# Routing of a mixture of experts: ranks in two products, totals and the largest count behind the token picks, slots counted from one

### What is the reference?

```python
def hierarchical_moe(h, w_grp, b_grp, w_exp, b_exp, w_gate, w_up, w_down):
    xt = h.reshape(-1, shp[-1])                                   # 256 tokens x 1024
    g_probs = softmax(xt @ w_grp + b_grp)                         # 4 groups
    g_val, g_idx = lax.top_k(g_probs, 1)
    e_logits = (xt @ w_exp + b_exp).reshape(-1, 4, 8)             # 8 experts a group
    e_probs = softmax(take_along_axis(e_logits, g_idx[:, :, None], axis=1)[:, 0])
    e_val, e_idx = lax.top_k(e_probs, 2)
    e_val = e_val / jnp.sum(e_val, axis=-1, keepdims=True)
    ...                                                           # combine: (tokens, 32 experts)
    for e in range(32):
        he = jax.nn.silu(xt @ w_gate[e]) * (xt @ w_up[e])         # 1024 -> 256
        y = y + combine[:, e:e + 1] * (he @ w_down[e])            # 256 -> 1024

# trunk, two layers: h = h + mixer; h = h + cross attention to 256 memory tokens; h = h + hierarchical_moe
# layer 0's mixer is a convolution module, layer 1's a multi-head latent attention
```

### What was edited?

- The ranks of both token tiles come from one product of 64 columns with `before`, and one more of 32 columns with `ones` that adds the first tile's totals to the second tile's ranks. Before, they took three products, with two for the totals in the same PSUM tile behind them, and VectorE waited for all five.
- The totals have a PSUM tile of their own, `tot`, in bank 3, filled after the ranks.
- Slots are counted from one: `slot_no` starts at 1, a token that isn't taken has slot 0, and the subtraction of one is gone.
- The largest count is taken by a new function `count_most`, after `pick_tokens` of the prologue; the copies that served only as waits are gone. VectorE waits for `routed` after its sweep, and not ahead of it.
- The two differences `gdiff` and `ediff`, which ScalarE exponentiates, come behind `taken`.
- TensorE waits, ahead of the first gate/up, until `tot` is freed.

```diff
@@ -323,6 +323,8 @@
         if l == 0:
             tiles.add("xv1_1_1", "act")
         tiles.add(f"rk{l}", "dve")
+        tiles.skip_to(3)
+        tiles.add(f"tot{l}", "dve")
         before_moe.append(dict(tiles.count, mid=0, ga_dve=0, ga_act=0))
         for o in ("filled", "dve", "act"):
             tiles.count[o] += in_a_sweep[o]
@@ -775,9 +777,9 @@
                                          base=0, pattern=[[1, P]], channel_multiplier=-1))
             step(nc.gpsimd.memset(mean_of[:, :], 1.0 / D))
             step(nc.gpsimd.memset(u_pad[:, :, 0:W - 1], 0.0))
-            step(nc.gpsimd.iota(slot_no_i[:, :], pattern=[[1, SLOTS]], base=0, channel_multiplier=0))
+            step(nc.gpsimd.iota(slot_no_i[:, :], pattern=[[1, SLOTS]], base=1, channel_multiplier=0))
             step(nc.gpsimd.tensor_copy(slot_no[:, :], slot_no_i[:, :]))
-            step(nc.gpsimd.tensor_scalar(desc[:, :], slot_no[:, 0:EG], -1.0, float(EG), ALU.mult, ALU.add))
+            step(nc.gpsimd.tensor_scalar(desc[:, :], slot_no[:, 0:EG], -1.0, float(EG + 1), ALU.mult, ALU.add))
 
             step(nc.gpsimd.memset(causal[:, :], 0.0))
             for c in (0, 2):
@@ -1311,31 +1313,31 @@
                 evac(ins, f"lg{l}")
                 wait_evac(dve, f"lg{l}")
                 first_of(logit[:, :, 0:G], gmax, G, group)
-                v.tensor_tensor(gdiff, logit[:, :, 0:G], over(gmax, G), ALU.subtract).then_inc(route_diff, 1)
-
                 step(v.tensor_tensor(masked, logit[:, :, G:].rearrange("p t (g e) -> p t g e", g=G),
                                      group.unsqueeze(3).to_broadcast([P, TT, G, EG]), ALU.mult))
                 step(v.tensor_reduce(out=mine, in_=masked.rearrange("p t g e -> p t e g"), axis=AX.X, op=ALU.add))
                 first_of(mine, m1, EG, first)
                 step(v.scalar_tensor_tensor(out=mine, in0=first, scalar=NEG, in1=mine, op0=ALU.mult, op1=ALU.add))
                 first_of(mine, m2, EG, second)
-                v.tensor_tensor(ediff, m2, m1, ALU.subtract).then_inc(route_diff, 1)
                 step(v.tensor_tensor(chosen, first, second, ALU.add))
                 v.tensor_tensor(taken, group.unsqueeze(3).to_broadcast([P, TT, G, EG]),
                                 chosen.unsqueeze(2).to_broadcast([P, TT, G, EG]), ALU.mult).then_inc(assigned, 1)
+                v.tensor_tensor(gdiff, logit[:, :, 0:G], over(gmax, G), ALU.subtract).then_inc(route_diff, 1)
+                v.tensor_tensor(ediff, m2, m1, ALU.subtract).then_inc(route_diff, 1)
 
                 dve.wait_ge(assigned, l + 1)
                 b = wait_filled(dve, f"rk{l}")
                 flat = taken.rearrange("p t g e -> p t (g e)")
-                step(v.scalar_tensor_tensor(out=slot, in0=b[:, 0:TT * E].rearrange("p (t n) -> p t n", t=TT), scalar=1.0,
-                                            in1=flat, op0=ALU.add, op1=ALU.mult))
-                step(v.tensor_scalar(slot, slot, -1.0, None, ALU.add))
-                step(v.tensor_reduce(out=rt[:, 38:39], in_=b[:, TT * E:(TT + 1) * E], axis=AX.X, op=ALU.max))
-                mark(v.tensor_copy(most[:, l:l + 1], rt[:, 38:39]))
-                dve.wait_ge(dve_step, n_steps)
-                evac(v.tensor_copy(rt[:, 39:40], rt[:, 38:39]), f"rk{l}")
+                evac(v.scalar_tensor_tensor(out=slot, in0=b[:, 0:TT * E].rearrange("p (t n) -> p t n", t=TT), scalar=1.0,
+                                            in1=flat, op0=ALU.add, op1=ALU.mult), f"rk{l}")
                 wait_evac(dve, f"rk{l}")
-                v.tensor_copy(rt[:, 39:40], rt[:, 38:39]).then_inc(routed, 1)
+
+            def count_most(l):
+
+                b = wait_filled(dve, f"tot{l}")
+                evac(v.tensor_reduce(out=rt[:, 38:39], in_=b[:, 0:E], axis=AX.X, op=ALU.max), f"tot{l}")
+                wait_evac(dve, f"tot{l}")
+                v.tensor_copy(most[:, l:l + 1], rt[:, 38:39]).then_inc(routed, 1)
 
             def weigh(l):
 
@@ -1406,6 +1408,8 @@
 
                 if pl.part == "prologue":
                     pick_tokens()
+                    if pl.repeat is None:
+                        count_most(l)
                     gathered(0)
                     if pl.repeat is None:
                         weigh(l)
@@ -1440,8 +1444,8 @@
 
             def moe(l):
                 a, b = sweeps[l]
+                sweep(a)
                 dve.wait_ge(routed, l + 1)
-                sweep(a)
                 n = dve.value_load(most[0:1, l:l + 1], min_val=0, max_val=T)
                 with dve.If(n > SLOTS):
                     dve.wait_ge(dve_freed, Place(a, "epilogue").freed(f"sc1_{NH - 1}_{TT - 1}")[0])
@@ -1728,12 +1732,11 @@
                 pe.wait_ge(assigned, l + 1)
                 taken = [rt[:, 280 + t * E:280 + (t + 1) * E] for t in range(TT)]
                 b = open_bank(pe, f"rk{l}")
-                mm(b[:, 0:E], lhsT=before[:, :], rhs=taken[0], start=True, stop=True)
-                mm(b[:, E:2 * E], lhsT=ones[:, :], rhs=taken[0], start=True, stop=False)
-                mm(b[:, E:2 * E], lhsT=before[:, :], rhs=taken[1], start=False, stop=True)
-                mm(b[:, 2 * E:3 * E], lhsT=ones[:, :], rhs=taken[0], start=True, stop=False)
-                ins = mm(b[:, 2 * E:3 * E], lhsT=ones[:, :], rhs=taken[1], start=False, stop=True)
-                fill(ins)
+                mm(b[:, 0:TT * E], lhsT=before[:, :], rhs=rt[:, 280:280 + TT * E], start=True, stop=False)
+                fill(mm(b[:, E:2 * E], lhsT=ones[:, :], rhs=taken[0], start=False, stop=True))
+                b = open_bank(pe, f"tot{l}")
+                mm(b[:, 0:E], lhsT=ones[:, :], rhs=taken[0], start=True, stop=False)
+                fill(mm(b[:, 0:E], lhsT=ones[:, :], rhs=taken[1], start=False, stop=True))
 
             def run_part(pl):
                 s = pl.s
@@ -1831,6 +1834,8 @@
 
                 if pl.part == "prologue":
                     gather(0)
+                    if pl.repeat is None:
+                        wait_evac(pe, f"tot{s.l}")
                     gate_up(0)
                     gather(1)
                     if s.late and pl.repeat is None:
```

### Where does the old version spend its time?

One profiled execution on the slowest core, in us unless ns is written; L12 is line 12 of the kernel. 1 busy time (PEld: TensorE's weight loads), 2 busy tenths in 40 slices (PEclk: granted clock), 3 DMA queues, 4 the chain that ended last, 5 costly groups with the idle time before them and its releaser, 6 DMA issues.

```text
span 989.9 us, 12992 instructions
## 1 busy us (share of the span) xinstructions
PE 837.0 (85%) x5174; PEld 517.0 (52%) x5174; DVE 325.4 (33%) x801; ACT 184.9 (19%) x445; POOL 36.8 (4%) x69
## 2 busy tenths in 40 slices
PE   4999979999989977687878897999997678686776
PEld 4888545586458533353434455558655335342342
DVE  2999973103131201122212246210323112221023
ACT  3301014202121100111003435420221111100012
POOL 3100000000000000000000005400000000000000
PEclk9999989999999988988889999999997898888998
DMA  8797432405348999999999560043041999999994
GB/s 277 213 344 234 129 119 86 169 1 220 130 147 325 410 421 422 422 421 422 423 416 389 182 213 1 22 170 133 38 154 70 423 421 420 422 422 421 422 421 183
DMA packets 75377, 264.27 MB, mean 267 GB/s; under 512 B 9105, under 2 KB 34707, under 8 KB 50751
## 3 DMA queue, kind: packets, MB, share of 16 engines
q1 hardware_dynamic: 75134, 262.91, 68.3%
q10 hardware_dynamic: 192, 0.68, 0.2%
HBM read 262.53 MB, written 1.05 MB: 266 GB/s over the span
## 4 chain that ended last, share of the span: by engine, by line
PE 51%; DMA 30%; DVE 14%; issue 1%; SPq 1%; POOL 1%; ACT 1%; POOLq 0%; DVEq 0%; ACTq 0%
DMA ring<-in_moe_w_down_dram 15%; PE bank L1604 14%; DMA ring<-in_moe_w_up_dram 14%; DVE scratch L1187 10%; PE bank L1592 7%; PE bank L1785 6%; PE bank L1820 4%; PE bank L1765 2%; PE bank L1829 2%; PE bank L1941 2%; PE bank L1705 1%; PE bank L1914 1%; PE bank L1682 1%; PE bank L1844 1%; PE bank L1962 1%
## 5 line engine op out<-in xcount | busy, mean ns | idle before, releaser
L1785 PE MATMUL bank<-ring,scratch 128*32 128x256 f32 x2048 | 152.7, 424 | 50.1 <-DMA ring<-in_moe_w_up_dram 41.5
L1785 PEld LDWEIGHTS bank<-ring,scratch 128*32 128x32 f32 x2048 | 74.6, 121 | 126.4 <-DMA ring<-in_moe_w_up_dram 56.2
L1820 PE MATMUL bank<-ring,scratch 128*32 128x512 f32 x512 | 72.7, 718 | 46.4 <-DMA ring<-in_moe_w_down_dram 38.4
L1604 PE MATMUL bank<-ring,hT 128*128 128x512 f32 x256 | 110.6, 593 | 0.0
L1187 DVE SCALAR_TENSOR_TENSOR scratch<-scratch,prmT 128x256 f32<-128x256 f32 x232 | 97.3, 501 | 0.0
L814 ACT ACTIVATE scratch<-bank 128x512 f32<-128x512 f32 (+3 forms) x82 | 42.9, 524 | 212.5 <-PE bank L1820 108.7
L1604 PEld LDWEIGHTS bank<-ring,hT 128*128 128x128 f32 x256 | 48.6, 190 | 59.6 <-issue 58.8
L1390 DVE TENSOR_TENSOR scratch<-scratch,bank 128x256 f32<-128x256 f32 x16 | 6.7, 421 | 205.2 <-ACT scratch L970 133.4
L1765 PE MATMUL bank<-scratch,xhat 128*128 128x128 f32 x512 | 62.5, 282 | 4.7 <-DVE scratch L1366 4.7
L1765 PEld LDWEIGHTS bank<-scratch,xhat 128*128 128x128 f32 x512 | 60.6, 196 | 11.1 <-issue 11.1
L1820 PEld LDWEIGHTS bank<-ring,scratch 128*32 128x32 f32 x512 | 19.2, 127 | 88.2 <-issue 76.9
(11 more groups left out here) (215 smaller groups left out, 833.5 us busy)
## 6 DMA issues: line engine op xcount, KB each, us to landing
ring<-in_moe_w_gate_dram SPq DMA_DIRECT2D x64, 1024.0 KB, 17.1
ring<-in_moe_w_up_dram SPq DMA_DIRECT2D x64, 1024.0 KB, 18.9
ring<-in_moe_w_down_dram SPq DMA_DIRECT2D x64, 1024.0 KB, 18.0
ring<-in_xa_wkv_dram SPq DMA_DIRECT2D x16, 1024.0 KB, 12.2
ring<-in_conv_w_in_dram SPq DMA_DIRECT2D x8, 1024.0 KB, 12.1
ring<-in_xa_wq_dram SPq DMA_DIRECT2D x8, 1024.0 KB, 8.7
ring<-in_xa_wo_dram SPq DMA_DIRECT2D x8, 1024.0 KB, 5.3
ring<-in_conv_w_out_dram SPq DMA_DIRECT2D x4, 1024.0 KB, 8.9
```

The source lines that it names most:

```text
L1604: ins = mm(b[:, :], lhsT=src[:, k, t * P:(t + 1) * P], rhs=unit(u0 + k // 4, 4, HALF)[:, k % 4, :], start=(k == 0), stop=(k == KD - 1))
L1785: ins = mm(b[e * SLOTS:(e + 1) * SLOTS, half * FF:(half + 1) * FF], lhsT=xg[:, k, q * QUAD + e, :], rhs=w[e][:, k, :], start=(half == k == ...
L1820: ins = mm(bs[f][e * SLOTS:(e + 1) * SLOTS, :], lhsT=hmidT[:, c, e * SLOTS:(e + 1) * SLOTS], rhs=w[e][:, c, f * HALF:(f + 1) * HALF], star ...
```

### How long did it take before?

| what | value |
|---|---|
| time, median of 3 runs (lowest to highest) | 993.69 us (992.52 to 996.41) |
| profiled execution: its time, its span | 991.65 us, 989.9 us |
| PE busy | 837.0 us (85%) |
| DVE busy | 325.4 us (33%) |
| ACT busy | 184.9 us (19%) |
| chain that ended last, by engine | PE 51%, DMA 30%, DVE 14% |
| DMA, 780 to 960 us | 422 GB/s |
| layer 1, timeline: start of DVE L1314 to start of L1316 | 745.05 to 745.13 us |
| layer 0, timeline: last value product ahead of the ranks (PE L1604) | ends at 291.22 us |

### Faster or slower?

The kernel needs nearly the same time, 0.29% less.

| | before | after |
|---|---|---|
| median (lowest to highest), 20 runs each | 995.28 us (992.27 to 1001.74) | 992.03 us (990.23 to 994.36) |
| profiled execution: its time, its span | 991.65, 989.9 us | 993.59, 991.9 us |

The ratio of after to before is 0.9971, with a 95% interval of 0.996 to 0.9983: 2.9 us of gain (1.7 to 4.0). The two profiled executions stand the other way round. The one of before is among the fastest of its kernel (992.27 to 1001.74 over 20 runs), the one of after among the slower ones of its own, so their spans can't be compared, only their stages.

A forecast was written before the change was run, and what follows sets the result against it. The chain from router product to gate/up was taken to set the time, with transfers waiting on a full ring. Layer 1's 2.4 us and layer 0's 1.7 us sum to 4.1: 993.7 to 989.6 us, range 987.0 to 992.0.

The forecast's parts named there:

- What bounds the kernel there: Router product to gate/up: one chain sets the time, TensorE waits for picks, weight ring full, 2 GB/s in layer 1's gather.
- The sum of what was removed: Rank products and VectorE operations between router and gather: 2.4 us off layer 1, 1.7 us off layer 0.
- The work put behind the picks: Two total products and three small VectorE operations, beside 0.77 us of picks and the 3.81 us gather, should be hidden.
- The gain of the whole: Both layers' savings reach the end, once per layer: 4.1 us, from 993.7 to 989.6 us.
- The clock at the gather: Layer 1's gather, half at 1.2 GHz: unmoved rise loses about 1.3 of 2.4 us; earlier rise wins one more microsecond.
- The branch that loses: Layer 1's gather starts earlier but the clock rises at its old moment: about 1.3 us go, leaving 990.9 us.
- The start value: Time of the whole kernel before the change, taken as 993.7 us, from which 4.1 us were subtracted.
- The rival that was named: Both layers: waiting for totals holds the first gate/up, costing transfers more than was saved, about 996 us; chance of slower 0.03.

### Why was the prediction right in its mechanism and missed the time?

**The main cause.** The change made the kernel 2.9 us faster (ratio 0.9971, 0.996 to 0.9983), because 1.7 us in layer 0 and 2.7 us in layer 1 left the stretch from router products to gather (15.70 to 14.02 us, 13.56 to 10.87 us). Weight transfers stand still at the end of this stretch until gate/up, right behind it, frees units of the ring, and so its length reaches the end. That such a shift reaches the end was measured for delays: with the token picks of the kernel before held back by 7.5 us in layer 0 alone the kernel took 11.4 us more (8.7 to 14.1), and with 7.4 us in layer 1 alone 9.6 us more (6.6 to 12.6). The forecast, 989.6 us, missed the measured 992.03 for two reasons: the starting value was 1.6 us too low, and less of the gain reached the end than was removed.

**What bounds the kernel there: right in layer 1, in part in layer 0.** The prediction said that TensorE waits for the picks while the ring of weights is full, and that the sweep behind it is bound by transfers that restart with gate/up. After the change layer 1 moved 3 GB/s during the gather and 422 GB/s behind it, and gate/up to last scatter took 223.65 us before and after. In layer 0 this holds only in part: two units freed by the value products were loaded beside the ranks and the gather (399 GB/s from 294 to 298 us before the change), and the transfers stood still only around the start of gate/up. The next ones were issued 3.7 us after the first gate/up product in both kernels. Layer 0's sweep was 1.7 us longer in the traced execution after (229.22 and 230.94 us), which the prediction doesn't have.

**The sum of what was removed: nearly right.** Forecast were 1.7 us in layer 0 and 2.4 in layer 1; the traces show 1.7 and 2.7. Layer 1 was 0.3 us short. Most of it is found: from slots to picks the wait that the slots' own step left was gone too (1.42 us before, 0.26 after, where 1.02 us were counted), and the router products ahead of it were a little slower before. Each half of the change alone took its part: the two rank products 0.79 and 1.27 us, VectorE's shorter chain 1.03 and 1.41 us.

**The work put behind the picks is hidden: right.** The totals and the count ended by 755.48 us, gate/up began at 760.77; in layer 0 it was 294.42 and 298.02.

**The gain of the whole: too large.** 4.1 us were forecast to reach the end, and 2.9 us did (1.7 to 4.0). The step that failed here is that the gain was carried from routing to the end as if TensorE's clock would then treat both kernels alike, but for the one gather. What the traces show is a clock that falls to 1.2 GHz in waits or shortly behind them and rises again at moments that differ with every shift and every execution: the query products of layer 1, far behind layer 0's routing, took 15.70 us in the profiled execution before and 18.11 after. Over eight profiled executions of different variants they took 15.7 us four times (twice with spare products in the waits ahead of them), 17.4 once and 18.1 three times; the three are the kernels with the change or half of it and without spare products. A burst of 32 down products near the end of layer 0's sweep took 5.34 us in the four executions without the change and 6.25 to 6.42 in the four with it or half of it. With either half of the change alone the gather of layer 1 took 6.38 and 6.47 us in place of 5.53, and the times fell by only 0.9 and 0.1 us, with intervals that hold zero. This speaks for the clock as what took a part of the gain. It isn't shown for the whole. With spare products in TensorE's waits of layer 1 the changed kernel was 5.1 us under the old one (988.43 and 993.54 us), with query products of 15.69 us in both and a gather of 3.81 us against 5.44. But the old kernel gained nothing clear of noise from the same spare products (0.4 us), and in the traces of the pair only layer 1's routing and gather were shorter, by 3.4 us, while layer 0's routing was not and its sweep was 1.6 us longer. How much the clock takes on average, and whether the sweep of layer 0 takes some by its transfers, stays open, since one execution of each kernel was profiled.

**The clock at the gather: neither branch.** The prediction named two ways out: the rise of the clock stays at its moment, and 1.3 us are lost, or it comes earlier, and one is won. The gather took 5.43 us after and 5.53 before: the rise moved along with the gather. The branch that loses appeared only with one half of the change at a time, with a gather of 6.38 and 6.47 us: 0.9 us went to it there.

The Trainium skill, "TensorE: Matmul & The Clock Gate", section "HAM oscillation — how this bites in real kernels", tells of bursts of products that start slow after each wait for a transfer. The trace agrees for a long wait on VectorE: with the picks of layer 0 held back the clock fell in the wait, and the gather took 6.05 us in place of 3.81. For a short one the clock fell later: behind 2.44 us of idle the gather began at full clock, lost it 0.7 us on and took 5.44 us, while behind 0.83 us it took 3.81. The same page of the Trainium skill, "Part 1: The HAM clock gate (the "warmup" mystery)", says that the number of slow products varies from run to run of one kernel; by that rule the gain at the end varies with it. The traces agree where two kernels are alike up to the same place: the query products took 15.70 us in the kernel before and 17.4 in the one with copies in layer 1 behind them, and layer 0 took 14.02 us from router to gather in the changed kernel and 15.68 in the one with spare products in layer 1.

**The start value: the larger miss.** 989.6 us was 993.7 less 4.1, and 993.7 is the term of this sum that was most off. The 993.7 came from three runs; over 20 runs the median of the kernel before is 995.28 us, 1.6 us higher. Of the 2.4 us between 989.6 and the measured 992.03 that is the larger part; 0.8 us are the gain that was too large (3.25 us between the medians against 4.1). The range ended at 992.0 and took no account of how little three runs say of a kernel that ranges over 9 us. Why the kernel before ranges so far was not looked into.

**The rival that was named: refuted.** The wait for the totals ahead of gate/up ended over five microseconds before gate/up began in layer 1, and 3.6 us before in layer 0.

### What carries over to other kernels?

A stretch in which the transfers stand still for want of free buffers is latency, and here the operations on its chain counted: split what the next step needs (ranks) from what is only needed later (totals, the count), and fill the second behind the first. Gains of a few microseconds meet TensorE's clock on their way to the end, so price each burst of products behind a wait at both levels and widen the range by it. Before a time is forecast to a few tenths of a per cent, look at the spread of the runs that the starting value rests on.

### What did the runs show of the hardware?

- A shorter wait can be worth more than its length: the wait of TensorE between ranks and gather fell from 2.44 to 0.83 us in the kernels with spare products, and the gather behind it from 5.44 to 3.81 us.
- The clock can fall behind a wait and not in it: after 2.44 us of idle the gather ran 0.7 us at full clock and then most of the rest at half.
- The other way round: with the picks of layer 0 held back by 7.5 us the gather there went from 3.81 to 6.05 us.
- The same code takes different times: two kernels alike up to the query products of layer 1 took 15.70 and 17.4 us for them, at full clock and with part of them at half.
- One kernel's profiled execution can mislead by more than the effect: before 989.9 and after 991.9 us of span, while the medians of 20 runs are 995.28 and 992.03 us.
